# A gate's norm on 8 cores: weight vector alone ahead of the matmul, root's factor as the sigmoid's scale

**Profiler page.** How to read it: one execution, slowest core, us unless ns; L and a number is a source line. 1 busy time by engine, 2 the same in 40 slices (tenths; PEclk the granted TensorE clock), 3 DMA queues, 4 the chain that set the end, 5 groups by cost and what they waited for, 6 DMA issues and landing times. The chain is left out here.

```text
span 1780.7 us, 26513 instructions; the slowest of 8 cores (1754.1 to 1780.7 us)
## 1 busy us (share of the span) xinstructions
PE 1438.1 (81%) x6850; PEld 642.3 (36%) x6984; DVE 879.9 (49%) x1297; ACT 828.5 (47%) x1186; POOL 408.2 (23%) x569
## 2 busy tenths in 40 slices
PE   3566778787667787879999939999899998999973
PEld 1232333333323333324444413444444444444431
DVE  4657464626574634125655532344544555454544
ACT  2252748587627486945455412233333343433332
POOL 1212231212232313211111111122222222322231
PEclk9686989999969899989999957888999999999987
DMA  8313030300230104249612004213231314231121
GB/s 196 61 66 96 7 95 7 95 7 16 83 94 11 43 7 75 46 86 180 156 37 70 16 25 122 63 47 90 69 102 51 98 51 112 67 93 51 51 52 60
DMA packets 44285, 122.68 MB, mean 69 GB/s; under 512 B 7263, under 2 KB 19824, under 8 KB 41072
## 3 DMA queue, kind: packets, MB, share of 16 engines
q1 hardware_dynamic: 27360, 96.89, 18.9%
q0 software_dynamic: 16784, 24.10, 8.4%
HBM read 102.98 MB, written 33.69 MB: 77 GB/s over the span
## 5 line engine op out<-in xcount | busy, mean ns | idle before, releaser
L574 ACT ACTIVATE pT<-ps 128x1024 bf16<-128x1024 f32 (+1 forms) x320 | 279.1, 891 | 205.5 <-PE ps L363 180.7
L379 PE MATMUL ps<-pT,V 128*128 128x512 bf16 (+3 forms) x619 | 183.6, 372 | 30.4 <-ACT dn L563 15.7
L363 PE MATMUL ps<-qT,kT 96*128 96x512 bf16 (+3 forms) x640 | 185.2, 373 | 20.9 <-ACT pT L574 15.5
L275 PE MATMUL ps<-hT,wreg 128*128 128x512 bf16 (+1 forms) x627 | 180.8, 406 | 23.0 <-DVE low L634 8.4
L1365 ACT ACTIVATE sa<-ps 128x512 bf16<-128x512 f32 x128 | 75.9, 593 | 144.0 <-PE ps L1194 104.1
L1194 PE MATMUL ps<-hu,wP 128*128 128x512 bf16 x501 | 127.7, 397 | 12.7 <-PEq L772 12.1
L1245 PE MATMUL ps<-wpg,x1nT 128*128 128x512 bf16 x504 | 121.1, 393 | 9.6 <-ACT x1nT L1385 9.1
L1436 DVE TENSOR_TENSOR t<-ps,sa 128x512 bf16<-128x512 f32 x128 | 85.8, 686 | 86.5 <-PE ps L1199 70.1
L1194 PE MATMUL ps<-wreg,wP 128*128 128x512 bf16 x497 | 125.4, 393 | 0.9
L680 DVE TENSOR_TENSOR pT<-pT,tri 128x256 bf16<-128x256 bf16 x128 | 37.6, 296 | 178.6 <-ACT pT L574 178.5
L478 POOL TENSOR_TENSOR dn<-dn,sg 128x512 f32<-128x512 f32 x32 | 36.7, 1148 | 380.3 <-ACT dn L566 379.9
(11 more groups left out here) (169 smaller groups left out, 2431.8 us busy)
## 6 DMA issues: line engine op xcount, KB each, us to landing
xtP<-x SPq DMA_DIRECT2D x32, 512.0 KB, 5.4
out<-xtP SPq DMA_DIRECT2D x32, 512.0 KB, 3.8
xt<-x SPq DMA_DIRECT2D x16, 512.0 KB, 6.6
hTG<-x SPq DMA_DIRECT2D x16, 512.0 KB, 8.6
hu<-hT SPq DMA_DIRECT2D x8, 1024.0 KB, 4.7
hTG<-hu SPq DMA_DIRECT2D x8, 1024.0 KB, 10.6
hu<-hu SPq DMA_DIRECT2D x4, 2048.0 KB, 12.3
wreg<-hu SPq DMA_DIRECT2D x4, 2048.0 KB, 13.2
```

Source lines behind the costliest of these rows:

```text
L275: ins = pe.matmul(ps[o][0:width, :], lhsT=w[:, k, col:col + width], rhs=hT[:, k, :], start=k == 0, stop=k == 7)
L363: ins = pe.matmul(ps[o][:, c0:512], lhsT=kT[0:96, 2 * i + hh, T * 128:(T + 1) * 128], rhs=qT[b % 2][0:96, 2 * i + hh, c0:512], start=True, ...
L379: ins = pe.matmul(ps[4 + hh][:, c0:512], lhsT=V[:, T, i, hh:hh + 2, :].rearrange("p a d -> p (a d)"), rhs=pT[f % 3][:, hh, c0:512], start= ...
L574: act.activation(out=pT[f % 3][:, :, c0:512], in_=big[:, 2 * (f % 2):2 * (f % 2) + 2, c0:512], func=AF.Exp, scale=SCALE).then_inc(*prob.ma ...
```

**Timings so far.**

| what | value |
|---|---|
| time, median of 3 runs (lowest, highest) | 1764.74 us (1764.38, 1796.88) |
| the profiled execution: time, span of its slowest core | 1782.63 us, 1780.7 us |
| spans of cores 0 to 7 | 1758.7, 1759.4, 1762.9, 1754.1, 1780.7, 1779.4, 1755.8, 1757.8 us |
| mean granted clock of cores 0 to 7 | 0.924, 0.923, 0.921, 0.923, 0.907, 0.907, 0.926, 0.923 |
| TensorE busy, slowest core | 1438.1 us (81%) |
| VectorE, ScalarE, GpSimd busy | 879.9 (49%), 828.5 (47%), 408.2 us (23%) |

**Computes.**

```python
def rmsnorm(x, g):
    y = x * lax.rsqrt(jnp.mean(x * x, axis=-1, keepdims=True) + EPS)
    return y * g

# attention, gated linear attention and their projections come first
merged = sigmoid(merge_a) * y_a + sigmoid(merge_b) * y_b
x = x + merged @ w_out                                  # x1
e = rmsnorm(p @ w_ple, ple_norm_g)
g_ple = sigmoid(rmsnorm(x, ple_gate_norm_g) @ w_ple_gate)
x = x + g_ple * e                                       # x2
return rmsnorm(x, final_norm_g)
```

**Patch.**

`x1n` is now the residual times the weight vector alone, without the root's factor. Since that factor is one number for each token, and tokens lie on the partitions of the gate's output, the sigmoid's activation takes it as its scale for each partition: sigmoid(r * (x1 * g) @ w). The root's column gets two buffers (columns 12 and 13), since it now lives until the sigmoid. On VectorE `x1n` no longer waits for the root and stands right behind the residual, ahead of the previous tile's final scaling; in the last four tiles it also follows its residual. Adding the embedding into `xt` waits for the sum of squares, which reads the same tile.

```diff
+                def x1_root(n):
+                    return st[:, 12 + n % 2:13 + n % 2]
...
+                        def x1_rsqrt(n):
+                            pool.wait_ge(*x1_sq.at(n))
+                            if n >= 2:
+                                pool.wait_ge(*pg_sig.at(n - 2))
+                            if n:
+                                pool.wait_ge(*x1_rs.at(n - 1))
+                            pool.tensor_tensor(out=st[:, 2:3], in0=st[:, 0:1], in1=powc[:, 0:1], op=ALU.add).then_inc(*ms_eps.mark(0, n))
+                            pool.wait_ge(*ms_eps.at(0, n))
+                            pool.tensor_tensor(out=x1_root(n), in0=st[:, 2:3], in1=powc[:, 1:2], op=ALU.pow).then_inc(*x1_rs.mark(n))
...
-                            rsqrt(0, x1_sq, x1_n, x1_rs, n)
+                            x1_rsqrt(n)
...
 # ScalarE
-                            act.activation(out=sig[n % 2][:], in_=bank_pair(pg_bank(n)), func=AF.Sigmoid).then_inc(*pg_sig.mark(n))
+                            act.wait_ge(*x1_rs.at(n))
+                            act.activation(out=sig[n % 2][:], in_=bank_pair(pg_bank(n)), func=AF.Sigmoid, scale=x1_root(n)).then_inc(*pg_sig.mark(n))
...
 # VectorE
-                            dve.wait_ge(*x1_rs.at(n))
-                            dve.scalar_tensor_tensor(out=x1n[n % 2][:], in0=xt[n % NX][:], scalar=st[:, 1:2], in1=gpg_bc[:],
-                                                     op0=ALU.mult, op1=ALU.mult).then_inc(*x1_n.mark(n))
+                            dve.wait_ge(*x1_done.at(n))
+                            dve.tensor_tensor(out=x1n[n % 2][:], in0=xt[n % NX][:], in1=gpg_bc[:], op=ALU.mult).then_inc(*x1_n.mark(n))
...
                             dve.wait_ge(*x1_n.at(n))
+                            dve.wait_ge(*x1_sq.at(n))
                             dve.tensor_tensor(out=xt[n % NX][:], in0=xt[n % NX][:], in1=et[n % 2][:], op=ALU.add).then_inc(*x2_done.mark(n))
...
                             residual(n)
+                            x1_norm(n)
                             if n:
                                 final(n - 1)
-                            x1_norm(n)
                             products(g + 1, 2 * t)
...
                         residual(TAIL)
+                        x1_norm(TAIL)
                         final(TAIL - 1)
                         evac_p(TAIL + 1)
-                        x1_norm(TAIL)
                         residual(TAIL + 1)
+                        x1_norm(TAIL + 1)
                         for n in range(TAIL, NT):
-                            if n + 1 < NT:
-                                x1_norm(n + 1)
                             embed(n)
                             if n > TAIL:
                                 final(n - 1)
                             if n + 2 < NT:
                                 evac_p(n + 2)
                                 residual(n + 2)
+                                x1_norm(n + 2)
                             gate_embed(n)
```

More of the change, by code:

```diff
@@ L1336, in _ @@
                         rsqrt(8, x2_sq, o_done, x2_rs, TAIL - 1)
-                        rsqrt(0, x1_sq, x1_n, x1_rs, TAIL)
+                        x1_rsqrt(TAIL)
                         load_p(TAIL + 2)
@@ L1340, in _ @@
                             if n + 1 < NT:
-                                rsqrt(0, x1_sq, x1_n, x1_rs, n + 1)
+                                x1_rsqrt(n + 1)
                             rsqrt(4, e_sq, e_n, e_rs, n)
```

**Predicted.** The prediction took TensorE to bound the kernel where the change acts: 1764.7 minus 43.5 us of waits gives 1721.2, and perhaps 2 us more from the last four tiles, so 1720 us; range 1710 to 1752.

**Outcome.** Change in run time: -2.7%.

The kernel takes 1719.18 us after the change (median of 4 runs, 1718.17 to 1721.02); the forecast was 1720. The ratio to the kernel before is 0.973, with a 95% interval of 0.9697 to 0.9762. In some executions two or four cores run at a lower mean granted clock and take 10 us or more longer, so a median of few runs can lie well above the lowest run of its kernel; a further run of the kernel before, 1856.04 us, is not in its 1764.74.

What follows compares the result with a forecast made beforehand.

Steps and rivals of the forecast that it cites:

- one cause: Before the transposes of x1n in each steady tile: x1n's write waits for GpSimd's root, stopping TensorE 1.51 us.
- some 2.4 us of slack: At the transposes of x1n after the change: x1n done about 1305.3, TensorE coming after the merge's last group, 1306.63 plus 1.03.
- no second stop: Steady part of the last pass: ScalarE, VectorE and GpSimd have slack, so no further TensorE stop behind the first.
- The term of the steady tiles: TensorE's wait for x1n in the last pass, 28 times on an undisturbed core: 43.5 us saved.
- The term of the last four tiles: Last four tiles, where the next residual stood behind x1n's wait on VectorE: may return 2 us more, an estimate.
- The strongest way to the other side: Denser TensorE stream granted 0.81 for all 28 steady tiles: some 124 us lost, about 1843 us; slower by over 2%: 0.08.

**Why the prediction was right, and which steps missed.**

The forecast was 1720 us, faster by over 2%, and 1719.18 us was measured. The main cause is as forecast: in 27 of the 28 steady tiles of the last pass TensorE stopped for 1.51 us before the transposes of `x1n`, because VectorE wrote `x1n` only 4.82 us after it began the residual. The change brings that to 1.32 us and takes the stop away. The 28 tiles took 564.63 us on core 0 before and 518.72 after, 45.9 us less; the passes ahead of them ended 1.75 us later and the last four tiles took 0.55 us more, which leaves the 43.6 us between the two spans of this core.

- The forecast named one cause: the write of `x1n` waits for GpSimd's root, although the residual was ready. That holds, and has two parts. With the root's wait gone but `x1n` still behind the previous tile's final scaling the kernel took 1745.36 us, and the 28 tiles returned 23.4 of the 45.9 us. With `x1n` ahead of the final scaling but still waiting for the root it took 1753.33 us, and they returned 12.0. Only both together bring `x1n` from 4.82 to 1.32 us behind the residual's start, well ahead of TensorE; each alone left it at 3.9 to 4.0 us, with TensorE still stopping for 0.7 us.
- What the prediction did not see is why the root came so late: GpSimd's add on one column took 1.03 us beside VectorE's final scaling and takes 0.19 us without it. It changes nothing in the sum, since the root left the path altogether, but it is why the order alone was worth 12 us, where I had expected it to gain nothing and to cost up to 15.
- That some 2.4 us of slack would replace the wait was a little too much: 1.93 us were measured, `x1n` being done at 1313.60 and TensorE coming at 1315.53.
- That no second stop stands behind the first holds for the steady tiles. With the root left out wholly, its sum of squares, power, scale and waits, they took 518.72 us, the same as with it, with TensorE busy 280 of 280 us in the middle on core 1.
- The term of the steady tiles was too small. The prediction took 43.5 us from the list of waits, of which 2.25 belong to the first of the last four tiles; so 41.3 for the steady ones, where 45.9 came (44.4 to 47.5 by core). The idle time of such a wait is counted from the modelled end of the matmuls before it, 1.51 us; from start to start the step shrank from 2.53 to 0.87 us, 1.66 a tile. Where nothing waits the merge's last group is put at 1.03 us, and yet the next group starts 0.87 us after it. Over 27 tiles that 0.15 makes 4 of the missing 4.6 us.
- The term of the last four tiles was wrong: 2.25 and 2 more us were to come back, and 0.55 us were lost on core 0 (69.81 to 70.36 us). Over the six cores that kept a mean granted clock of 0.92 or more before it lies between 0.4 gained and 2.8 lost, so what is sure is that nothing came back. TensorE did not wait 2.25 us for `x1n` any longer, but then 4.79 us for a load of p, before 4.11. With that load issued early the runs in which no core fell behind stayed at 1719 us, since ScalarE's copy of the transposed `x1n` was next in line; with the root left out wholly this stretch fell to 60.29 us. In the trace the copy stands in ScalarE's list behind the sum of squares of a later tile, which waits for its load of x. So the rows show the chain through ScalarE as what holds the last tiles, though the run without the root also took GpSimd's part out. The clock has a share in the 0.55: on core 0 the last 16 gate matmuls took 5.30 us after the change and 3.61 before. The two wrong terms, 4.6 too little and 4.8 too much on core 0, cancel, so the agreement of the total to 1 us is in part luck.
- The strongest way to the other side was that a TensorE without gaps would be granted 0.81 for the whole steady part, for 1843 us. It did not come: in the profiled execution all 8 cores were granted 1.00 from 1160 to 1640 us, and in the four runs after the change no core's mean clock lay below 0.916. Whether a denser stream makes a lower clock likelier in other runs isn't settled by so few.

**What to carry to other kernels.**

A factor that is one number per row can be taken off the operand of a matmul and applied to its output, where an activation takes it as a scale for 0.09 us; what counts is that a chain of three engines (sum of squares, root, scaling) then runs beside the matmuls and not ahead of them. Move the freed operation in its engine's order too, or it goes on waiting for the same engine through its neighbour: here the order alone brought a quarter of the steady tiles' gain (12.0 of 45.9 us) and the dependence alone a half (23.4). Size such a stop by start-to-start times of the steady period, and forecast the last tiles apart from it, by the waits that stand next in line.

**What the runs showed of the hardware.**

GpSimd's add on a 128x1 column took 0.19 us alone, 1.03 us beside VectorE's final scaling and 0.89 us beside `x1n`, and its power on one column 0.55 us alone and 1.50 us beside the final scaling; both VectorE operations read two tiles in SBUF. Beside VectorE's scaling of the embedding, which reads one tile in PSUM and one in SBUF, the add took 0.19 us. A tiny operation on the path can so be stretched fivefold by what a neighbour does. TensorE, busy 310 of 310 us on core 1 after the change, kept a granted clock of 1.00, while on core 4 of the kernel before it was granted 0.81 when busy 79.38 of 80 us; what sets the clock apart stays open. A sigmoid over 128x1024 took 1023 ns, and 1114 ns with its scale read from a column.
